# Last output projection and first unit of the last FFN with unsplit weights, in a two-layer macaron decoder step

### What is the reference?

```python
x = layer_norm(ALPHA * x + 0.5 * swiglu(x, ffn1_w_gate, ffn1_w_up, ffn1_w_down), ln1_g, ln1_b)
xp, q, k, v, xq, gates = split(x @ w_in)            # pool input, window attention, cross query, 3 gates
merged = (sigmoid(g0) * (y_pool @ w_br_pool) + sigmoid(g1) * (y_swa @ w_br_swa)
          + sigmoid(g2) * (y_x @ w_br_cross))
x = layer_norm(ALPHA * x + merged @ w_o, ln2_g, ln2_b)
x = layer_norm(ALPHA * x + 0.5 * swiglu(x, ffn2_w_gate, ffn2_w_up, ffn2_w_down), ln3_g, ln3_b)
```

### What was edited?

The eight wo blocks of the last layer and the first g and u block of the last FFN become plain: no split, and each product is one float32 matmul of 128 columns for each block. Their data is turned into one float32 tile, `turned`, so the second part of the merged tokens is no longer formed; the two blocks of a pair go to two PSUM banks. Splitting of later blocks is re-ordered by three limits in `reach`. The ten output stores of the last layer, which stood ahead of its wo blocks, are issued in five parts among its gate blocks 6 to 18. The pooling inputs of both layers use banks 6 and 7 instead of 0 and 1, and four landing buffers join two g units earlier. Two small scalings of parameters move from the mixing stage to the norm ahead of it. The diff, cut to its core:

```diff
+PLAIN = [n for n, b in enumerate(BLOCKS) if b[0][0] == "mem" or b[0][:2] == ("wo", L - 1) or b[0][1:] == (2 * L - 1, 0)]
+
+
 def plain(n):
-    return BLOCKS[n][0][0] == "mem"
+    return n in PLAIN
...
-    unused = [i for i in range(n + 1, len(BLOCKS)) if plain(i)][:1]
-    return min([last] + [NO[i + NR - 1] for i in unused])
+    unused = [i for i in range(n + 1, len(BLOCKS)) if BLOCKS[i][0][0] == "mem"][:1]
+    tail = [NO[to] for upto, to in ((AT["wo", L - 1, 0], AT["br", L - 1, KC - 1]), (AT["wo", L - 1, 2], AT["u", 2 * L - 1, 1]),
+                                    (AT["wo", L - 1, 4], AT["u", 2 * L - 1, 2])) if n < upto]
+    return min([last] + [NO[i + NR - 1] for i in unused] + tail)
...
-MORE = {AT["q", L - 1, 2]: 1, AT["gate", L - 1, 0]: 1, AT["wo", L - 1, 6]: 2, AT["g", 2 * L - 1, 4]: 2,
-        AT["g", 2 * L - 1, 5]: 2, AT["g", 2 * L - 1, 7]: 2}
+MORE = {AT["q", L - 1, 2]: 1, AT["gate", L - 1, 0]: 1, AT["wo", L - 1, 6]: 2, AT["g", 2 * L - 1, 2]: 2,
+        AT["g", 2 * L - 1, 3]: 2, AT["g", 2 * L - 1, 7]: 2}
...
+        turned = at("turned", [KC, TOK], F32, 0)
...
-        out_bank = (3, 4, 0, 1)
+        out_bank = (3, 0, 6, 3)
+        XP_BANK = 6
+
+        def stream_bank(n):
+            key = BLOCKS[n][0]
+            return XP_BANK + key[2] if key[0] == "xp" else n % 2
...
-            def store(l):
+            def store(l, part):
...
+                if part == 0:
+                    sp.wait_ge(mem_kv, 4 * (l + 1))
+                    sp.dma_start(mk_out[l], mk[:, :, :]).then_inc(stored, 16)
...
+                elif part == 1:
+                    sp.wait_ge(cache_in, (l + 1) * 80)
+                    sp.wait_ge(xp_in, 2 * (l + 1))
...
-                if key[0] == "wo" and key[2] == 0:
-                    store(key[1])
+                if key == ("wo", 0, 0):
+                    for part in range(5):
+                        store(0, part)
+                if key[:2] == ("gate", L - 1) and key[2] % 3 == 0 and key[2] >= 6 and key[2] < 21:
+                    store(L - 1, key[2] // 3 - 2)
...
-                    nc.scalar.activation(mgs[:, 2 * k:2 * k + 2, 0, 0:TOK], turned_pair(6 + k % 2), ACT.Copy).then_inc(mg_hi, 1)
+                    nc.scalar.activation(turned[:, 2 * k:2 * k + 2, :], turned_pair(6 + k % 2), ACT.Copy).then_inc(mg_hi, 1)
+                    act.drain().then_inc(bank_free[6 + k % 2], 1)
...
+                prep_after(AT["wo", l, 1])
                 prime(ACT.Sqrt)
-                for k in range(pairs):
-                    if k < pairs - 1:
-                        for i in range(2):
-                            prep_after(AT["wo", l, 2 * k + i])
-                prep_after(AT["wo", l, KC - 2])
+                prep_after(AT["wo", l, 3])
+                prep_after(AT["wo", l, KC - 1])
                 token_std(0)
                 for k in range(pairs):
...
-                    nc.scalar.activation(xs[:, 2 * k:2 * k + 2, 0, T - TOK:T], turned_pair(4 + k % 2), ACT.Copy).then_inc(x_hi, 2)
-                prep_after(AT["wo", l, KC - 1])
+                    nc.scalar.activation(turned[:, 2 * k:2 * k + 2, :], turned_pair(4 + k), ACT.Copy).then_inc(y_copied, 1)
+                    nc.scalar.activation(xs[:, 2 * k:2 * k + 2, 0, T - TOK:T], turned_pair(4 + k), ACT.Copy).then_inc(x_hi, 2)
...
+            def out_residual(k, b, done):
+
+                xk = x_tok[0:TOK, pair_cols(k)]
+                two = [t.rearrange("p (s c) -> p s c", s=2) for t in (xk, xk)]
+                dve.wait_ge(x_tok_ready, 1)
+                dve.wait_ge(blk_done, done + 1)
+                nc.vector.tensor_tensor(two[0], two[1], psum[0:TOK, b:b + 2, 0:P], ALU.add).then_inc(added, 1)
+                freed(b)
+                dve.sem_inc(bank_free[b + 1], 1)
+                nc.vector.bn_stats(stats[0:TOK, k, :], xk).then_inc(stats_ready, 1)
...
-                def rest_of_merged(k):
-                    b = 6 + k % 2
-                    dve.wait_ge(mg_hi, l * KC + k + 1)
-                    nc.vector.tensor_tensor(mgs[:, 2 * k:2 * k + 2, 1, 0:TOK], turned_pair(b),
-                                            mgs[:, 2 * k:2 * k + 2, 0, 0:TOK].bitcast(F32), ALU.subtract).then_inc(mg_lo, 1)
-                    freed(b)
...
-                    if k > 0:
-                        rest_of_merged(k - 1)
-                rest_of_merged(pairs - 1)
-                prep_after(n)
+                prep_after(AT["wo", l, 1])
                 for k in range(pairs):
-                    token_residual(0, k, out_bank[k], AT["wo", l, 2 * k + 1])
-                    if k < pairs - 2:
-                        prep_after(AT["wo", l, 2 * k + 1])
+                    out_residual(k, out_bank[k], AT["wo", l, 2 * k + 1])
+                    if k < pairs - 1:
+                        prep_after(AT["wo", l, 2 * k + 3])
                 token_norm(0)
 
...
                 for k in range(2, pairs):
-                    rest_of_y(k - 2)
                     scale(0, k)
-                for k in range(2, pairs):
+                for k in range(pairs):
                     rest_of_y(k)
-                prep_after(AT["wo", l, KC - 3])
-                prep_after(AT["wo", l, KC - 1])
 
             def norm(l, which):
...
+            def plain_pair(outs, first, c):
+
+                if c == 0:
+                    pe.wait_ge(*landed(first))
+                    pe.wait_ge(*landed(first + 1))
+                for i in range(2):
+                    last = nc.tensor.matmul(outs[i], turned[:, c, :], landing[ROOM[first + i]][:, c * P:(c + 1) * P],
+                                            start=c == 0, stop=c == KC - 1)
+                return last
...
+                    if j == 0:
+                        bank_read(2, 0)
...
+                    if j == 0:
+                        for c in range(KC):
+
+                            for k in {0: (0, 1), 2: (2,), 4: (3,)}.get(c, ()):
+                                pe.wait_ge(y_ready, k + 1)
+                                turn_pair(4 + k, y_tok[0:TOK, pair_cols(k)]).then_inc(y_turned, 1)
+                            pe.wait_ge(y_copied, c // 2 + 1)
+                            last = plain_pair((bank[0][0:TOK, 0:P], bank[2][0:TOK, P:2 * P]), AT["g", fb, 0], c)
+                        last.then_inc(blk_done, 2)
+                        continue
...
                     for c in range(KC):
-                        if j == 0:
-
-                            for k in {0: (0, 1), 2: (2,), 4: (3,)}.get(c, ()):
-                                pe.wait_ge(y_ready, k + 1)
-                                turn_pair(4 + k % 2, y_tok[0:TOK, pair_cols(k)]).then_inc(y_turned, 1)
+                        if j == 1:
                             pe.wait_ge(x_lo, x_event(fb) * KC + c + 1)
...
-                    w = two_blocks(AT["wo", l, 2 * k])
                     for c in chunks:
-                        pe.wait_ge(mg_lo, l * KC + c // 2 + 1)
-                        last = product(out_of(out_bank[k]), (mgs[:, c, 0, 0:TOK], mgs[:, c, 1, 0:TOK]), w(c), c == 0, c == KC - 1)
+                        pe.wait_ge(mg_hi, l * KC + c // 2 + 1)
+                        last = plain_pair([bank[out_bank[k] + i][0:TOK, 0:P] for i in range(2)], AT["wo", l, 2 * k], c)
...
                     claim(out_bank[k])
+                    claim(out_bank[k] + 1)
...
-                    b = n % 2
+                    b = stream_bank(n)
                     before = BLOCKS[n - 2][0]
-                    if before[0] == "k":
+                    if key[0] == "xp":
+                        claim(b)
+                    elif key == ("xq", l, 0):
                         pe.wait_ge(rope_raw, 5 * l + 1)
-                    elif before[0] == "v":
+                    elif key == ("xq", l, 1):
                         pe.wait_ge(v_raw, l + 1)
-                    elif before[0] == "xp":
-                        pe.wait_ge(xp_sum, 2 * l + before[2] + 1)
```

More of the change, by code:

```diff
@@ L298, in build @@
         h_turned, x_turned, x_tok_ready = sem("h_turned"), sem("x_turned"), sem("x_tok_ready")
+        y_copied = sem("y_copied")
         m_turned, y_turned, rows_in = sem("m_turned"), sem("y_turned"), [sem(f"rows_in{i}") for i in range(2)]
@@ new lines, in store @@
+                if part == 0:
+                    sp.wait_ge(mem_kv, 4 * (l + 1))
+                    sp.dma_start(mk_out[l], mk[:, :, :]).then_inc(stored, 16)
+                    sp.dma_start(mv_out[l], mv[:, :, :]).then_inc(stored, 16)
+                elif part == 1:
+                    sp.wait_ge(cache_in, (l + 1) * 80)
+                    sp.wait_ge(xp_in, 2 * (l + 1))
+                    with nc.allow_non_contiguous_dma(reason="15 columns of state"):
+                        sp.dma_start(pool_out[l], xb[:, :, n2:n2 + POOL_STATE]).then_inc(stored, 16)
+                        sp.dma_start(pools_out[l], xb[:, :, n2 + POOL_STATE + DEC_T:n2 + 2 * POOL_STATE + DEC_T]).then_inc(stored, 16)
+                elif part == 2:
```

(42 more changed lines are left out.)

### What does the profiler show before the change?

One profiled execution on the slowest core, in us unless ns is written; L12 is line 12 of the kernel. 1 busy time (PEld: TensorE's weight loads), 2 busy tenths in 40 slices (PEclk: granted clock), 3 DMA queues, 4 the chain that ended last, 5 costly groups with the idle time before them and its releaser, 6 DMA issues.

```text
span 994.0 us, 20291 instructions; the slowest of 8 cores (990.5 to 994.0 us)
## 1 busy us (share of the span) xinstructions
PE 951.2 (96%) x6702; PEld 920.9 (93%) x6702; DVE 690.8 (69%) x1062; ACT 548.2 (55%) x942; POOL 107.5 (11%) x136
## 2 busy tenths in 40 slices
PE   6999999999999999999999999999999899879996
PEld 5999999999998999989999998999998889769996
DVE  4444444446677776888777778777768887878886
ACT  5434343333455675556666556566645667656773
POOL 0000000012450000062000034000013600000000
PEclk9999999999999999999999999999999999979999
DMA  8965554453486549558777867777774987999991
GB/s 247 329 183 149 147 145 129 142 143 123 130 237 169 147 132 192 170 143 246 218 231 215 237 184 197 229 224 220 227 222 132 331 243 204 299 326 321 327 315 36
DMA packets 61909, 204.77 MB, mean 206 GB/s; under 512 B 9648, under 2 KB 11056, under 8 KB 61536
## 3 DMA queue, kind: packets, MB, share of 16 engines
q1 hardware_dynamic: 61808, 203.48, 70.3%
HBM read 201.78 MB, written 1.80 MB: 205 GB/s over the span
## 4 chain that ended last, share of the span: by engine, by line
PE 83%; issue 5%; DVE 5%; ACT 3%; DVEq 2%; DMA 1%; SPq 1%; POOL 0%; ACTq 0%; POOLq 0%
PE psum L1455 28%; PE psum L1445 12%; PE psum L1446 12%; PE psum L1447 12%; PE psum L1457 11%; ACT wh L608 2%; PE psum L1454 2%; DVE wl L957 1%; PE psum L1778 1%; PE psum L1635 1%; DVEq L961 1%; DMA raw<-in_w 1%; PE psum L1763 1%; PE psum L1637 1%; PE psum L1730 1%
## 5 line engine op out<-in xcount | busy, mean ns | idle before, releaser
L957 DVE TENSOR_TENSOR wl<-raw,wh 128x1024 fp32r<-128x1024 f32 (+1 forms) x370 | 445.8, 1214 | 177.3 <-ACT wh L608 172.0
L608 ACT ACTIVATE wh<-raw 128x1024 fp32r<-128x1024 f32 (+1 forms) x370 | 378.2, 1034 | 157.7 <-PE psum L1447 95.6
L1455 PE MATMUL psum<-xs,wh 128*128 128x400 f32 (+3 forms) x1040 | 310.2, 366 | 6.9 <-DVE xs L1189 4.2
L1457 PE MATMUL psum<-xs,wl 128*128 128x200 f32 (+3 forms) x910 | 230.5, 253 | 0.0
L1455 PEld LDWEIGHTS psum<-xs,wh 128*128 128x128 f32 x1040 | 189.7, 189 | 14.8 <-issue 13.8
L1457 PEld LDWEIGHTS psum<-xs,wl 128*128 128x128 f32 x910 | 174.2, 191 | 0.1
L1445 PE MATMUL psum<-xs,wh 128*128 128x326 f32 x368 | 116.5, 316 | 10.4 <-DVE xs L1410 8.6
L1446 PE MATMUL psum<-xs,wh 128*128 128x326 f32 x368 | 115.9, 315 | 0.0
L1447 PE MATMUL psum<-xs,wl 128*128 128x326 f32 x368 | 115.4, 314 | 0.0
L1455 PE MATMUL psum<-hs,wh 128*128 128x400 f32 x352 | 104.0, 366 | 0.0
L1457 PE MATMUL psum<-hs,wl 128*128 128x200 f32 x336 | 85.3, 254 | 0.0
(11 more groups left out here) (214 smaller groups left out, 1490.8 us busy)
## 6 DMA issues: line engine op xcount, KB each, us to landing
raw<-in_w SPq DMA_DIRECT2D x346, 512.0 KB, 5.4
raw<-in_w SPq DMA_DIRECT2D x32, 384.0 KB, 4.4
cst<-in_cst SPq DMA_DIRECT2D x1, 1363.0 KB, 17.4
x<-in_x SPq DMA_DIRECT2D x4, 326.0 KB, 7.2
norm_rows<-in_rows SPq DMA_DIRECT2D x2, 576.0 KB
raw<-in_w SPq DMA_DIRECT2D x8, 128.0 KB, 6.6
mem<-in_mem SPq DMA_DIRECT2D x2, 512.0 KB, 15.1
mks<-in_mks SPq DMA_DIRECT2D x2, 256.0 KB, 4.3
```

The lines of the kernel that those rows point to most:

```text
L608: nc.scalar.activation(wh[:, slot(b), 0:cols], landing[ROOM[b]][:, 0:cols], ACT.Copy).then_inc(w_hi, 1)
L957: nc.vector.tensor_tensor(wl[:, slot(b), part], landing[ROOM[b]][:, part], wh[:, slot(b), part].bitcast(F32), ALU.subtract).then_inc(w_lo, 1)
L1455: out = nc.tensor.matmul(both, w[0], v, start=first, stop=last)
L1457: out = nc.tensor.matmul(bank[b][:, 0:n], w[1], v[:, 0, :], start=False, stop=False)
```

### How fast was the old version?

| | |
|---|---|
| time, median of 3 runs | 994.95 us |
| time of the profiled execution | 995.58 us |
| its span on the slowest core | 994.0 us |
| spans of the 8 cores | 990.5 to 994.0 us |
| granted TensorE clock, all cores | 0.991 to 0.994 |
| PE busy | 951.2 us (96%) |
| DVE busy | 690.8 us (69%) |
| ACT busy | 548.2 us (55%) |
| DMA queue 1, share of 16 engines | 70.3% |
| chain that ended last | PE 83%, issue 5%, DVE 5%, ACT 3% |
| VectorE split of a block (L957) | 370 times, mean 1,214 ns |
| ScalarE copy of a block (L608) | 370 times, mean 1,034 ns |

### What was expected?

It took a relay between VectorE and TensorE, with VectorE nearly always busy, to bound the kernel around the change. The terms 3 + 3 + 2 - 1.5 - 2 + 0.5 gave about 5 us, taken as 4.5: 990.5 us, range 987 to 994.5.

### What happened to the run time?

Run time stayed within half a per cent, up by 0.35%.

The changed kernel took 999.49 us (median of 7 runs) beside 995.53 us for the kernel before (also 7): a ratio of 1.0035, 95% interval 1.0025 to 1.0045. It is slower by 0.35%, where 990.5 us was forecast. One of the seven executions (1044.12 us) and six of the 41 of the kernel before beside the experiments ran with a whole die at a low clock, and the ratios, the counts of pairs and the medians of cores leave them out. In its profiled execution (999.95 us) core 3 has the longest span, 998.4 us; core 5 has 990.7. Before, the eight cores lay within 3.5 us (990.5 to 994.0), now within 7.7.

What follows compares the result with a forecast made beforehand.

Steps and rivals of the forecast that it cites:

- VectorE saved 11.7 us of splits: Merge and output projection: VectorE loses ten splits at 1.17 us each, and the second parts of the merged tokens.
- The merge wins about 3 us: Merging of the branches: it follows TensorE's pace and wins about 3 us.
- The output projection ends 3 us earlier, less 2 us for splits that need weights: Output projection: ends some 3 us earlier; six splits between residuals, needing weights at DMA share near 1.0, cost about 2.
- The strongest way to slower: Ahead of residuals: unsplit blocks hold landing buffers, later split blocks arrive late, TensorE idles; near 997 us, slower 0.09.
- The dearer matmuls cost 3.2 us: TensorE's 40 unsplit products of two blocks: 0.44 us instead of 0.36, 3.2 us in all, more at low clock.
- The wait for the layer norm stays: Ahead of the last FFN: TensorE's wait for the layer norm itself stays; it was 3.96 us for the normalised tokens.
- The first units win 2 us and give back 1.5: First FFN units: find their weights split, winning 2 us; the first unit gives back about 1.5 to the low clock.
- Stores and banks give half a microsecond: Last layer's stores among the gates, and the pooling banks: may give half a microsecond.

Runs made afterwards that it cites:

- unsplit weights alone: The changed kernel with last-layer output stores back in one group ahead of the output projection and pooling inputs back in banks 0 and 1: 1003.52 us (1.0088).
- both series: The changed kernel's first seven runs, 999.49 us (1.0035), and the same kernel run again unchanged beside two variants, 1001.19 us (1.0059).
- the other parts alone: The kernel before plus the five-part stores, pooling inputs in banks 6 and 7 and moved scalings, all weights still split: 996.17 us (1.0009).

### Why was the prediction wrong?

**The main cause.** VectorE takes its work in the order of the program, and the change put six splits of FFN weights (the gate and up blocks g1 to u3) between it and the four residuals of the output projection. Before, the six splits in these places were those of four blocks of the projection and of the first gate and up block, the next that TensorE needed. The new ones are of blocks that TensorE took up much later: on the slowest core g1 landed at 868.4 us and TensorE came to it at 890.9. The first split waited for this landing, VectorE stood idle for 7.31 us, and the layer norm began that much later. From the last turned merged tokens to the first turned y passed 17.0 to 20.9 us instead of 14.0. With these splits moved behind the norm the stretch was 14.2 to 14.3 us on all eight cores, and cores at full clock ended at a median of 991.0 us, beside 994.0 with the change and 992.2 before. That is shown. The move alone doesn't repair the whole kernel's time: it took 999.26 us, as 16 of 40 neighbouring pairs of cores ran the last FFN at a granted clock of 0.81, which cost a core 6 to 7 us there. Where no pair had that clock, four executions with a shorter wait (the splits moved, the queue's wait for the branch blocks moved, or both) took 993.47 to 996.50 us, and nine of the changed kernel 998.06 to 999.95.

**VectorE saved 11.7 us of splits.** The splits and second parts did go. But ten splits fewer are worth something only where VectorE is what the others wait for; here it then waited for a transfer.

**The merge wins about 3 us.** It won 1.7 us on average (18.6 instead of 20.3 us, from the turning of x to the last turned merged tokens).

**The output projection ends 3 us earlier, less 2 us for splits that need weights.** This step failed: instead of 1 us won, the stretch grew by 4.3 us on average and by up to 6.9 us. The danger was seen and priced at 2 us with one look at the mean DMA share; what was missed is when g1 lands. It landed at 861.0 to 868.4 us in the changed kernel and at 864.0 to 867.7 before. So it was in time for its old place, behind the norm, and late for its new one, ahead of the residuals. The time was lost either way. In the changed kernel the queue that issues the transfers is held until the first pair of branch blocks is done (6.2 us), and the transfers had a share of 0.00 and 0.07 at 848 to 852 us; with that wait moved behind the projection's blocks g1 landed at 852.8 to 860.9 us and the stretch was 15.6 us. With the stores put back ahead of the projection's blocks there was no such pause, g1 landed at 861.4 to 866.5 us, and the stretch was as long, 18.5 us. The 3 us to be won were not there either: without any split in the way the stretch took 14.2 us, no less than before, as TensorE's own matmuls then set the pace.

**The strongest way to slower, with a chance of 0.09 for slower.** It was half right. VectorE did wait for blocks ahead of the residuals and TensorE did idle. The reason given, landing buffers held by unsplit blocks, was not it: g1 and u1 take over the buffers of branch blocks, which are split, g2 to u3 new ones, and the waits for buffers of unsplit blocks (9.6 us in three) fell on later blocks.

**The dearer matmuls cost 3.2 us.** The price of a product was right, 0.45 us for two blocks where 0.44 was forecast, but it isn't what made the kernel slower: with half of the projection's columns left out the stretch stayed at 18.3 us and the kernel took 998.39 us. It shows only once the splits are out of the way, as said above.

**The wait for the layer norm stays.** It grew: on the slowest core TensorE waited 5.08 us for the normalised tokens, where it was 3.96. Its last product of the projection ended at 878.4 us, but a split of two blocks held VectorE until 879.1, and the last two residuals came behind it. With the splits behind the norm it was 3.51 us.

**The first units win 2 us and give back 1.5.** From the first turning of y to the end 114.3 us passed instead of 115.8, a gain of 1.5 us where a net 0.5 was forecast. No run shows the two terms apart.

**Stores and banks give half a microsecond.** Alone, with the moved scalings, they gave nothing: 996.17 us, a ratio of 1.0009 (1.0000 to 1.0019). A wait of TensorE of 2.1 us became one of 2.5 us some 9 us later, and the mean clock from 765 to 800 us was 0.85 to 0.95 on the eight cores, where it was 0.95 to 1.00. Beside unsplit weights they may even cost: with stores and banks taken back the turning of x began at 841.1 us on average, and at 843.4 in the changed kernel run beside it. That is one profile each.

**The mean and the slowest core.** The averages add up to +0.3 - 1.7 + 4.3 - 1.5 = 1.4 us. The metric is the slowest of eight cores, and the stretch with the new wait for a transfer differs from core to core (17.0 to 20.9 us), where it was the same on all before (13.9 to 14.1 us). That spread brought the rest: the slowest span went from 994.0 to 998.4 us, while the core with the shortest went from 990.5 to 990.7.

**What stays open.** Why pairs of cores fall to 0.81. Among the executions compared it was seen only with the whole projection unsplit: on 4 of 52 pairs of the changed kernel over both series (none of 24 in the first), on 12 of 16 with unsplit weights alone, on 44 of 100 in the three variants with a shorter wait; on none of 140 pairs of the kernel before run beside them, none of 40 with the other parts alone, none of 40 with half of the projection's columns. That points to the unsplit weights, and perhaps to the full work of these matmuls just ahead of the last FFN. But none of 40 beside 4 of 52 can be chance (about one in ten), and the trigger was not isolated. Nor is it known whether it is the same event as in six other executions of the kernel before, in which all four cores of a die had mean clocks of 0.81 to 0.97.

### What carries over to other kernels?

Before work is taken off an engine, ask what it will wait for next. In a program's fixed order, a wait for a transfer should not stand ahead of work on the critical path: place look-ahead work where its data surely has landed, and read from the trace when it lands, not the mean DMA share. A wait that differs between cores costs its worst case where the slowest core is the time.

### What did the runs show of the hardware that was not expected?

Behind the stretch in which TensorE waited for y its clock stood at 0.50, the lower of its two levels (1.2 GHz), and came back to 1.00. After that some pairs of neighbouring cores went to 0.81 instead, and stayed there to the end of TensorE's work, over 100 us, with PE busy for 49.29 of 50 us; the transfers kept their 335 GB/s. With the splits behind the norm, core 2 shows the three values one after the other (0.50 from 876 to 880 us, 1.00 from 882 to 884, 0.81 from 886 on):

```profile
876.00:880.00 4.00, 3.65 (x20) 3.42 (x19) 3.91 (x7) 1.34 (x6) 0.00 (x0) 0.50 0.88 326
...
882.00:884.00 2.00, 2.00 (x20) 2.00 (x19) 1.59 (x4) 1.98 (x3) 0.00 (x0) 1.00 1.05 244
...
886.00:888.00 2.00, 1.16 (x9) 1.19 (x10) 1.17 (x3) 2.00 (x3) 0.00 (x0) 0.81 1.05 360
```

From the first turning of y to the end such a core needed 119.9 to 122.0 us; the other cores needed 114.2 to 115.1 on average.

The Trainium skill, "TensorE: Matmul & The Clock Gate", Part 1, tells of a peak-current limiter that takes a whole die to 13/16 of the clock once three of its cores run dense matmuls. The level agrees with the 0.81 of these traces. In the kernels traced here the rest differs, and the measurement decides: single pairs fell while the other pair of the same die stayed at 1.00 (cores 2 and 3 beside 0 and 1), and all eight cores of the kernel before ran at mean clocks of 0.991 to 0.994 with PE busy for 96% of the span on the slowest. Six other executions of the kernel before did have a whole die at mean clocks of 0.81 to 0.97.
